# First mixer: memory's tokens turned unscaled, keys and values in one product, weights in quarters

### What does this kernel compute?

```python
def rmsnorm(x, g):
    xf = x.astype(jnp.float32)
    y = xf * lax.rsqrt(jnp.mean(jnp.square(xf), axis=-1, keepdims=True) + RMS_EPS)
    return (y * g.astype(jnp.float32)).astype(x.dtype)

def memory_cross_attention(qm, mem_n, w_kv):
    km, vm = jnp.split(mem_n @ w_kv, 2, axis=-1)      # 256 x 256 each
...

def first_block(x, mem, ...):                          # x, mem: 256 x 1024
    h = rmsnorm(x, norm_pre_mix[l])
    z = h @ w_in[l]                                    # 1024 x 2182
    g_u, g_v, f_q, f_k, f_v, f_gate, m_q = jnp.split(z, splits, axis=-1)
...
    mem_n = rmsnorm(mem, norm_mem[l])
    out_c = memory_cross_attention(m_q, mem_n, w_mem_kv[l])
...

# later mixer: the bias of every (query, key) pair from a table of 32 buckets
    dist = pos.reshape(B, nb, BLOCK)[..., :, None] - posb[..., None, :]
    bias = rel_bias[t5_bucket(dist)].astype(jnp.float32)
```

### What does the change do?

Memory's tokens are turned as they land, and their reciprocal norms are applied to the rows of the product when ScalarE copies it out of PSUM. The weights of keys and values come as four blocks of 256 x 512; each is multiplied with both tiles of tokens, keys and values side by side, and the keys are turned afterwards. The turns of x stand between those products. The norm vectors are loaded by ScalarE's queue. ScalarE's order is another at the start, x's sums before memory's. GpSimd makes one row of distances in place of eight chunks, and VectorE compares two tensors of places for a chunk of marks. SyncE's loads stand in another order.

```diff
-    blocks += [columns(i["w_mem_kv"][0][half * 512:(half + 1) * 512, :], c, 256) for c in (0, 256) for half in range(2)]
+    blocks += [columns(i["w_mem_kv"][0][quarter * 256:(quarter + 1) * 256, :], 0, 512) for quarter in range(4)]
...
+        def norm_place(n):
+            return {0: 2, 1: 0}.get(n, 2 * n)
...
+        def scale_x_vector():
             for t in range(TT):
-                c = 2 * n + t
-                nc.vector.wait_ge(norm_rstd, c + 1)
-                if t == 0 and n:
-                    nc.vector.wait_ge(h_psum, 8 * n)
-                nc.vector.tensor_scalar(to[:, t, :], source[:, t, :], rstd[:, c:c + 1], None, ALU.mult).then_inc(tokens_scaled, 1)
...
+                nc.vector.wait_ge(norm_rstd, norm_place(1) + t + 1)
+                nc.vector.tensor_scalar(x_scaled[:, t, :], x[:, t, :], rstd[:, 2 + t:3 + t], None, ALU.mult).then_inc(tokens_scaled, 1)
+
+        def tile_tensor_turn(n, t, source):
+            for k in range(KD):
+                last = nc.tensor.transpose(turned(n, k)[:, t * P:(t + 1) * P], source[:, t, k * P:(k + 1) * P], ident[:, :])
+                if t == TT - 1:
+                    last.then_inc(h_psum, 1)
...
-        def dist_pool(c):
-            if c >= 2:
-                nc.gpsimd.wait_ge(hot_ready, c - 1)
-            w = window[:, 8 * c:8 * c + 8]
-            key = bass.AP(tensor=w.tensor, offset=w.offset, ap=[list(w.ap[0]), [1, 8], [1, P]])
-            query = window[:, 127 + 8 * c:135 + 8 * c].unsqueeze(2).to_broadcast([P, 8, P])
-            nc.gpsimd.tensor_tensor(dist[c % 2].rearrange("p (j u) -> p j u", j=8), query, key, ALU.subtract).then_inc(dist_ready, 1)
+        def apart_pool():
+            nc.gpsimd.wait_ge(window_landed, 64)
+            nc.gpsimd.tensor_tensor(apart, window[:, 0:191], window[:, 127:128].to_broadcast([P, 191]), ALU.subtract).then_inc(apart_ready, 1)
+
+        def places_vector():
+
+            nc.vector.wait_ge(apart_ready, 1)
+            dve_then(nc.vector.tensor_scalar(key_at, apart, 0.0, None, ALU.add))
+            dve_then(nc.vector.tensor_scalar(query_at, apart, edges[:, 0:1], None, ALU.subtract))
 
         def hot_vector(c):
 
-            nc.vector.wait_ge(dist_ready, c + 1)
             if c >= 2:
                 nc.vector.wait_ge(bias_psum, c - 1)
-            nc.vector.tensor_scalar(hot[c % 2], dist[c % 2], edges[:, 0:1], None, ALU.is_ge).then_inc(hot_ready, 1)
+            w = key_at[:, 8 * c:8 * c + 8]
+            key = bass.AP(tensor=w.tensor, offset=w.offset, ap=[list(w.ap[0]), [1, 8], [1, P]])
+            query = query_at[:, 127 + 8 * c:135 + 8 * c].unsqueeze(2).to_broadcast([P, 8, P])
+            nc.vector.tensor_tensor(hot[c % 2].rearrange("p (j u) -> p j u", j=8), query, key, ALU.is_ge).then_inc(hot_ready, 1)
...
         def _(scalar):
-            norm_scalar_sums(0, mem, lambda e, t: e.wait_ge(mem_landed[t], 16))
-            round_block(0)
+            row = 0
+            for source in gain_sources:
+                n = source.shape[0] * KD
+                scalar.dma_start(gain_rows[row:row + n, :], source.rearrange("a (k p) -> (a k) p", p=P)).then_inc(gain_landed, 16)
+                row += n
             scalar.wait_ge(gain_psum, 1)
             nc.scalar.copy(gain_col[:, :], ps[:, 7, 0:GAIN_ROWS]).then_inc(gain_ready, 1)
             scalar.wait_ge(gain_ready, 1)
-            norm_scalar_round(0, range(KD // 2))
+            norm_scalar_round(0, range(0, 2))
+            round_block(0)
+            norm_scalar_round(0, range(2, 4))
             round_block(1)
-            norm_scalar_round(0, range(KD // 2, KD))
+            norm_scalar_round(0, range(4, KD))
             round_block(2)
+            norm_scalar_sums(1, x, lambda e, t: e.wait_ge(x_landed, 16))
             round_block(3)
-            norm_scalar_sums(1, x, lambda e, t: e.wait_ge(x_landed, 16))
+            norm_scalar_sums(0, mem, lambda e, t: e.wait_ge(mem_landed[t], 16))
+
+            def memory_out(t):
+                scalar.wait_ge(block_used, 4)
+                scalar.wait_ge(norm_rstd, norm_place(0) + TT)
+                both = arena[:, 256 * t:256 * t + 2 * 4876].rearrange("p (a c) -> p a c", a=2)[:, :, 0:256]
+                nc.scalar.activation(both, ps[:, 4 + t, :].rearrange("p (a c) -> p a c", a=2), ACT.Copy,
+                                     scale=rstd[:, t:t + 1]).then_inc(proj_out, 1)
...
             round_block(4)
-            project_out(0)
             norm_scalar_round(1)
+            round_block(5)
+            memory_out(0)
+            memory_out(1)
             scalar.wait_ge(table_ready, 1)
             nc.scalar.copy(table_hi, table).then_inc(table_hi_ready, 1)
-            round_block(5)
-            project_out(1)
             round_block(6)
+            memory_keys_out()
             round_block(7)
...
         def _(vector):
-            norm_vector_scale(0, mem, mem)
+            norm_vector_split(0, range(0, 2))
             split_block(0)
-            norm_vector_split(0, range(KD // 2))
+            norm_vector_split(0, range(2, 4))
             split_block(1)
-            norm_vector_split(0, range(KD // 2, KD))
+            norm_vector_split(0, range(4, KD))
             split_block(2)
+            scale_x_vector()
             split_block(3)
-            norm_vector_scale(1, x_scaled, x)
             split_block(4)
...
             vector.wait_ge(table_landed, 144)
+            places_vector()
             nc.vector.tensor_tensor(table, table, table_below, ALU.subtract).then_inc(table_ready, 1)
             norm_vector_split(1)
             vector.wait_ge(table_hi_ready, 1)
...
-            norm_tensor_turn(0, mem, turn_gains)
+            for t in range(TT):
+                tensor.wait_ge(mem_landed[t], 16)
+                tile_tensor_turn(0, t, mem)
+            turn_gains()
...
+            for quarter in range(4):
+                for t in range(TT):
+                    memory_products(quarter, t)
+                    if quarter > 1 and t == 0:
+                        x_tile = quarter - 2
+                        tensor.wait_ge(tokens_scaled, x_tile + 1)
+                        tile_tensor_turn(1, x_tile, x_scaled)
+            project(2, (0,))
+            memory_keys_turn()
+            project(2, (1,))
             tensor.wait_ge(table_ready, 2)
             bias_tensor(0)
```

More of the change, by code:

```diff
@@ L193, in pool_then @@
             nc.gpsimd.wait_ge(pool_step, chain["pool"])
-        FIRST_HALVES = 4
+        FIRST_QUARTERS = 4
         def home(ring, b):
             k, n = blocks[b].shape[1], blocks[b].shape[2]
-            if b < FIRST_HALVES:
+            if b < FIRST_QUARTERS:
                 return ring[:, b // 2, b % 2 * BLK // 2:b % 2 * BLK // 2 + k * n]
-            return ring[:, (b - FIRST_HALVES) % RING, 0:k * n]
+            return ring[:, (b - FIRST_QUARTERS) % RING, 0:k * n]
         def shape(b):
@@ L227, in round_block @@
                 return
-            if b >= FIRST_HALVES:
-                nc.scalar.wait_ge(block_used, max(b - RING + 1, min(2 * (b - FIRST_HALVES + 1), FIRST_HALVES)) + RAW * turn)
+            if b >= FIRST_QUARTERS:
+                nc.scalar.wait_ge(block_used, max(b - RING + 1, min(2 * (b - FIRST_QUARTERS + 1), FIRST_QUARTERS)) + RAW * turn)
             nc.scalar.wait_ge(landed[b % RAW], 16 * (b // RAW + 1) + 16 * turn)
@@ L427, in norm_pool @@
                 c = 2 * n + t
-                nc.gpsimd.wait_ge(sumsq_ready, c + 1)
+                nc.gpsimd.wait_ge(sumsq_ready, norm_place(n) + t + 1)
                 rsqrt_pool(rstd[:, c:c + 1], sums[:, c:c + 1], D, norm_rstd)
@@ L435, in add_normed_pool @@
                 rsqrt_pool(rstd[:, c:c + 1], sums[:, c + 2:c + 3], D, y_rstd)
-        def norm_vector_scale(n, to, source):
+        def scale_x_vector():
             for t in range(TT):
-                c = 2 * n + t
-                nc.vector.wait_ge(norm_rstd, c + 1)
-                if t == 0 and n:
-                    nc.vector.wait_ge(h_psum, 8 * n)
-                nc.vector.tensor_scalar(to[:, t, :], source[:, t, :], rstd[:, c:c + 1], None, ALU.mult).then_inc(tokens_scaled, 1)
[L445 to L453, removed]
+                nc.vector.wait_ge(norm_rstd, norm_place(1) + t + 1)
[5 more added lines that the diff above has]
+                    last.then_inc(h_psum, 1)
         def x_halves(r, t, half):
@@ L861, in build @@
         mem = carve(0, TT, D)
-        x_scaled = carve(0, TT, D)
+        x_scaled = carve(2048, TT, D)
         uv = carve(0, TT, 768)
@@ L868, in build @@
         vm = carve(4876, TT, 256)
+        km_rows = carve(0, TT, 256)
+        k_turned = sem("k_turned")
         ws = carve(5388, G, P)
@@ L908, in build @@
         I_V, I_U, I_FV, I_FQK, I_MQ = (first["in"] + n for n in (0, 2, 4, 6, 9))
-        PROJ = [(km, first["kv"], 4, True), (vm, first["kv"] + 2, 5, False), (uv[:, :, 384:768], I_V, 6, False),
+        PROJ = [None, None, (uv[:, :, 384:768], I_V, 6, False),
```

(96 more changed lines are left out.)

### Where does the old version spend its time?

One profiled execution on the slowest core, in us unless ns is written; L12 is line 12 of the kernel. 1 busy time (PEld: TensorE's weight loads), 2 busy tenths in 40 slices (PEclk: granted clock), 3 DMA queues, 4 the chain that ended last, 5 costly groups with the idle time before them and its releaser, 6 DMA issues.

```text
span 1230.9 us, 17297 instructions
## 1 busy us (share of the span) xinstructions
PE 1208.1 (98%) x6738; PEld 1038.1 (84%) x6738; DVE 897.8 (73%) x1090; ACT 608.7 (49%) x767; POOL 123.4 (10%) x177
## 2 busy tenths in 40 slices
PE   7999999999999999999999999999999999999998
PEld 7996788888888888967888888888888877888887
DVE  6956777767977676685877676877676895877665
ACT  6665444443644434675544444544444776544432
POOL 4510300000400000250000000100000430000000
PEclk9999999999999999999999999999999999999999
DMA  7982585556566556443656555656554414655530
GB/s 259 319 233 99 119 278 189 178 211 205 166 222 199 186 189 200 162 149 103 202 179 201 184 191 171 207 181 200 182 181 154 137 35 138 205 184 192 192 115 35
DMA packets 156200, 219.37 MB, mean 178 GB/s; under 512 B 6264, under 2 KB 134332, under 8 KB 156012
## 3 DMA queue, kind: packets, MB, share of 16 engines
q1 hardware_dynamic: 153772, 212.29, 53.1%
q0 software_dynamic: 2368, 6.26, 2.2%
HBM read 213.27 MB, written 5.27 MB: 178 GB/s over the span
## 4 chain that ended last, share of the span: by engine, by line
PE 91%; DVE 4%; ACT 2%; POOL 1%; issue 1%; DMA 0%; SPq 0%; DVEq 0%; ACTq 0%; POOLq 0%
PE ps L286 31%; PE ps L290 16%; PE ps L262 13%; PE ps L263 13%; PE ps L264 13%; PE ps L731 1%; PE ps L706 1%; PE ps L719 1%; PE ps L475 1%; DVE w_lo L239 1%; POOL small L419 0%; DVE h_both L540 0%; DMA scratch<-in_ffn_norm 0%; PE ps L984 0%; DVE arena L821 0%
## 5 line engine op out<-in xcount | busy, mean ns | idle before, releaser
L239 DVE TENSOR_TENSOR w_lo<-raw,w_hi 128x2048 fp32r<-128x2048 f32 (+3 forms) x198 | 450.3, 2275 | 150.9 <-ACT w_hi L232 148.4
L232 ACT CAST w_hi<-raw 128x2048 fp32r<-128x2048 f32 (+3 forms) x200 | 374.3, 1875 | 368.7 <-PE ps L290 244.7
L286 PE MATMUL ps<-h_both,w_hi 128*128 128x512 f32 x1664 | 401.2, 390 | 0.0
L286 PEld LDWEIGHTS ps<-h_both,w_hi 128*128 128x128 f32 x1664 | 306.8, 188 | 59.5
L290 PEld LDWEIGHTS ps<-h_both,w_lo 128*128 128x128 f32 x1664 | 217.2, 191 | 10.5
L290 PE MATMUL ps<-h_both,w_lo 128*128 128x256 f32 x1664 | 221.0, 283 | 0.0
L262 PE MATMUL ps<-w_hi,act_hi 128*128 128x512 f32 x500 | 195.9, 392 | 1.9 <-DVE act_lo L1245 0.9
L263 PE MATMUL ps<-w_lo,act_hi 128*128 128x512 f32 x500 | 195.2, 390 | 0.0
L264 PE MATMUL ps<-w_hi,act_lo 128*128 128x512 f32 x500 | 194.6, 389 | 0.0
L320 DVE TENSOR_REDUCE arena<-ps 128x512 f32<-128x1024 f32 x104 | 127.2, 1223 | 78.1 <-PE ps L290 77.6
L262 PEld LDWEIGHTS ps<-w_hi,act_hi 128*128 128x128 f32 x500 | 94.1, 188 | 21.4 <-DVE act_lo L2066 1.4
(11 more groups left out here) (270 smaller groups left out, 1076.4 us busy)
## 6 DMA issues: line engine op xcount, KB each, us to landing
raw<-in_ffn_wg SPq DMA_DIRECT2D x44, 1024.0 KB, 5.3
raw<-in_ffn_wu SPq DMA_DIRECT2D x44, 1024.0 KB, 5.3
raw<-in_ffn_wd SPq DMA_DIRECT2D x44, 1024.0 KB, 4.9
raw<-in_w_ff SPq DMA_DIRECT2D x32, 1024.0 KB, 5.5
raw<-in_a_w_in SPq DMA_DIRECT2D x5, 1024.0 KB, 5.3
raw<-in_w_in SPq DMA_DIRECT2D x4, 1024.0 KB, 11.8
raw<-in_w_out SPq DMA_DIRECT2D x4, 1024.0 KB, 7.9
raw<-in_a_w_out SPq DMA_DIRECT2D x4, 1024.0 KB, 4.9
```

The lines of the kernel that those rows point to most:

```text
L232: nc.scalar.copy(home(w_hi, b), raw[:, b % RAW, 0:n]).then_inc(hi_ready, 1)
L239: nc.vector.tensor_tensor(home(w_lo, b), raw[:, b % RAW, 0:n], home(w_hi, b).bitcast(F32), ALU.subtract).then_inc(lo_ready, 1)
L286: return nc.tensor.matmul(ps[:, bank + f, :], hi[:, k, f * P:(f + 1) * P], h_both[:, k, :, :].rearrange("p a b -> p (a b)"), start=wait_h ...
```

### What were the times without the change?

| | us |
|---|---|
| median of the runs | 1233.08 |
| the profiled execution, its own time | 1232.97 |
| its span | 1230.9 |
| PE busy (98% of the span) | 1208.1 |
| DVE busy (73%) | 897.8 |
| ACT busy (49%) | 608.7 |
| POOL busy (10%) | 123.4 |
| PE waits over 0.2 us in the first 110 us, all | 7.5, 2.1, 0.5, 0.4, 0.3 |
| first turn of memory's tokens begins | 7.55 |
| turn of x's tokens begins, 1.91 long | 23.03 |
| first product of x's tokens begins | 27.68 |

### What happened to the run time?

The kernel needs nearly the same time, 0.17% more.

The changed kernel took 1234.74 us (median of 19 runs, 1233.33 to 1237.35), the kernel before 1232.82 (19 runs, 1232.53 to 1233.97): ratio 1.0017, 95% interval 1.0011 to 1.0022. The change makes the kernel slower by about 1.9 us. Six of its 19 runs lie between 1236.18 and 1237.35, the other 13 between 1233.33 and 1234.94 (their median 1234.21). The profiled execution, 1236.5 us with a span of 1234.3, is one of the six.

What follows compares the result with a forecast made beforehand. TensorE was taken as the bound: despite 0.3 to 0.4 us won at the start, block 5's products begin 1.8 us later, carried to the end: 1234.8 us, between 1231.5 and 1237.2.

Steps and rivals of the forecast that it cites:

- TensorE bounds the kernel, and only its start or a new hole counts: From memory's first product at 12.45 us TensorE hardly idles beyond 0.38 us, so only an earlier start or new hole matters.
- The earlier turns win only 0.3 to 0.4 us: At the start, the first block's rounding now follows two token roundings; first product near 12.1 us, 0.3 to 0.4 won.
- The keys' turn, put at about 0.4 us: On TensorE, turning the keys after the joint keys-and-values products was claimed to add about 0.4 us.
- The table's rounding comes late and the wait is 2.5 us: VectorE waits until about 31 us, then marks and block 5's split end at 34.2; TensorE, ready at 31.7, waits 2.5.
- The 1.8 us go to the end: Block 5's products, the second half, start 1.8 us later than at 32.47, and that delay carries to the kernel's end.
- The other side, full speed before the first products, 1231 us or less: Rival: earlier turns bring full speed before TensorE's products, removing half speed to 16.6 us; faster by over 0.2% got 0.2.

### Why was the prediction right?

The main cause of the measured +1.92 us (1232.82 to 1234.74, ratio 1.0017): after the change TensorE stands still for 2.17 us before the products of block 5 (the second half of the weights of v), because VectorE splits that block late. VectorE waited 1.68 us for the table's rounding, which the change put behind block 5's rounding and two copies out of PSUM in ScalarE's order, and then made marks that take 1.22 us instead of 0.74. With block 5 split ahead of the table and the marks, and all else left as changed, the kernel took 1232.69 us (ratio 0.9994, 0.9984 to 1.0003); with the table rounded ahead of block 5 and the copies, 1233.0 (0.9996, 0.9986 to 1.0005). Either order alone takes the loss away.

**TensorE bounds the kernel, and only its start or a new hole counts.** Right. VectorE lost 8.1 us of busy time and GpSimd 20, without a gain, and the 2.17 us of TensorE's hole made the loss.

**The earlier turns win only 0.3 to 0.4 us.** Right, though the exact hit at the first product is luck. In the profile that product stood at 12.01 us where 12.1 was forecast and 12.45 stood before: the gain's turn (TensorE's turn of the norm vectors) moved from 10.04 to 8.30, but then the first weight block is rounded and split, and TensorE waits 3.38 us. With that block handled first, the first product stood at 11.09. The 0.44 us isn't fixed: in five executions with the changed kernel's start that turn came between 8.30 and 9.43, as the norm vectors landed, and the first product at 12.01, 12.15, 12.49, 12.55 and 13.18. The later ones reached full speed sooner, and at the last product ahead of the keys' turn the five were 0.14 to 0.67 us earlier than the kernel before (31.75). The keys' turn, put at about 0.4 us, takes 0.35 to 0.44.

**The table's rounding comes late and the wait is 2.5 us.** Right in mechanism and nearly in size: the table's rest began at 31.23 us (forecast about 31), the marks took 1.22 (forecast 1.2), the products were released at 34.38 (forecast 34.2), and TensorE was through the keys' turn at 32.21 (forecast 31.7), so the wait was 2.17.

**The 1.8 us go to the end.** Right. With the idle time filled with useless products the clock stayed full, the marks' product behind block 5 came 2.11 us later than before, and the span was 2.1 us longer. In the profiles of the changed kernel and of its six variants this product lies between 2.05 us earlier and 3.49 later than before, and the span differs by the same to within 0.2 us: nothing behind it gives any of it back.

**What the sum lacked: the clock.** In the profiled execution the granted clock fell to its lower level behind the wait: 0.57 from 34 to 38 us, and 24 products took 5.85 us instead of 4.27, another 1.58 us. This was no term of the prediction. The profiled run, 1236.5 us, is one of six of nineteen above 1236; the other thirteen have their median at 1234.21. The median of all, 1234.74, is made of both groups, so that it lies only 0.06 us from the forecast is luck (the forecast also started from 1233.08, not 1232.82). With the wait filled, two profiles (five and nine useless products) show 1.00 there, which points to the idle time as what the drop hangs on; but a wait of 2.73 us, in the kernel with the first weight block handled first, was followed by a full clock. The runs agree in part: the two kernels with an unfilled wait spread over 4.0 and 3.4 us, those with the wait filled or gone over 1.1 to 2.2. Of the six, four have the lowest mean granted clock of the nineteen (0.996; the two others 0.999). But a mean of 0.997 stands also beside the slowest two of the eight runs with nine useless products, so the clock falls in some runs where this wait is filled. How much of the six runs' time is the drop behind the wait stays open, since only the profiled one has a trace. The Trainium skill, "TensorE: Matmul & The Clock Gate", section "HAM oscillation — how this bites in real kernels", describes this pattern, a wait and then a batch of products at half speed. The trace agrees with the pattern, with 1.58 us for one wait of 2.17. The waits in the Trainium skill's example there are longer, about 3 to 5 us.

**The other side, full speed before the first products, 1231 us or less.** In the changed kernel it didn't come: in the profiled execution products ran at half speed until 17.3 us (16.6 before). But what was to follow from it, an earlier x, has worth once the wait is gone: with the first weight block handled ahead of the tokens and block 5 split first, the kernel took 1230.98 us (ratio 0.9981, 0.9971 to 0.9990). The clock has a part in it, though full speed came during the products and not before them: in the two profiles with the first block ahead it began at 14.8 and 15.1 us, in the five with the changed kernel's start at 16.1 to 17.3. With the first block ahead and the wait left in, the kernel took 1234.74 us (ratio 1.0014, 1.0004 to 1.0023), no gain that is clear of noise: x's second turn came 1.76 us earlier, but the wait grew to 2.73, because VectorE's table rest took 0.82 us instead of 0.29 beside an operation of GpSimd, and block 5's products came 1.24 earlier. The one profile shows those 1.24 us and a full clock; whether the clock took them in the other runs is not settled.

### What carries over to other kernels?

Where each engine works through one fixed order, an operation moved ahead in one engine's order delays everything behind it there, also what it has nothing to do with: look for the next thing that another engine waits for (here a rounding of 0.36 us) and put it first, or let the other engine do its own urgent work before that wait. A start that comes earlier can be lost in the next hole on the bounding engine: here it brought no gain clear of noise with the wait in place, and about 1.6 us without it. When a change opens a wait on TensorE like this one (2.17 us), count with the wait and, in some executions, with half-speed products behind it (1.58 us here).

### What did the hardware show?

The time of this kernel spreads more with the wait in it: the changed kernel's runs lie 4.0 us apart (1233.33 to 1237.35), those of the kernel before 1.4 to 2.2 in three groups of runs, those with block 5 split first 1.2. In the profiled execution, 1236.5 us, the clock of TensorE makes 1.58 us of it. The start of full speed differs with no change of code that bears on it: at 17.3 us in the changed kernel's profile, at about 16.1 in that with the table rounded first, where the first product had even begun later (12.49 against 12.01). It is read from the products' spacing, 0.43 us for 512 columns and then 0.23: over 12 to 16 us the granted clock reads 1.00 in both.

A queue of its own brought the norm vectors' landing forward by no more than the earlier issue: ScalarE issues the six transfers between 0.8 and 3.5 us, SyncE did between 2.7 and 5.2, and their turn, at 10.04 before, still waits for them until 9.43 us in one execution (8.30 without a wait in another). In both, their queue's packets moved among those of the large loads, from 3 us to 8 or 9. The Trainium skill, "Trainium Kernel Development and Optimization", section "Key Constraints", says that transfers of several queues run on the same 16 DMA engines and interleave, so that another queue only saves time of issue; the rows agree with the interleaving.

VectorE's and GpSimd's operations get in each other's way. The table's subtraction of 128 x 128, before and after the change:

```profile
24.77 1.98 DVE L1920 TENSOR_TENSOR arena<-arena 128x128 f32<-128x128 f32 x1
...
24.63 0.29 DVE L1934 TENSOR_TENSOR arena<-arena 128x128 f32<-128x128 f32 x1
```

It took 1.98 us while GpSimd subtracted distances (until 26.6 us), and takes 0.29 with GpSimd idle. The Trainium skill, "SBUF — State Buffer", section "SBUF: two separate sides", says that the two share a pair of ports which one of them holds for a whole instruction; the two durations agree with it. Before, VectorE worked without a gap from that subtraction to block 5's split, and TensorE waited 0.38 us for the split, so no more than 0.38 us could be won there; in the changed kernel VectorE stands still for 1.40 us right behind the subtraction, until ScalarE has rounded the first piece of x. GpSimd's one operation that is left in this stretch, a selection, still costs: with block 5 split first, the split took 2.47 us beside it (1.76 with GpSimd idle, in the kernel with the first block ahead too), and TensorE waited 0.20. Before, the delay fell on the selection itself, which took 2.71 us beside VectorE's marks and split, and takes 0.87 to 0.88 in most of the other profiles.
